# Order of the four matmuls per weight chunk: high, high, low, low becomes high, low, high, low

## What was changed

In mode F the low pass of m = 0 is issued right after the high pass of m = 0, and likewise for m = 1. The operands, the flags, the number of passes and the semaphore behind the last pass stay as they are.

```diff
                             if stage.mode == "F":
                                 for m in range(2):
+                                    out = acc[:, 2 * (g % 2) + m, :]
                                     cols = slice(c * 2 * P + m * P, c * 2 * P + (m + 1) * P)
 
-                                    pe.matmul(acc[:, 2 * (g % 2) + m, :], w_h[:, cols], pair[:, :, kc, :], start=begin,
-                                              stop=False, skip_group_check=True)
-                                for m in range(2):
-                                    cols = slice(c * 2 * P + m * P, c * 2 * P + (m + 1) * P)
-                                    mm = pe.matmul(acc[:, 2 * (g % 2) + m, 0:T], w_l[:, cols], pair[:, 0, kc, :], start=False,
-                                                   stop=end, skip_group_check=True)
+                                    pe.matmul(out, w_h[:, cols], pair[:, :, kc, :], start=begin, stop=False,
+                                              skip_group_check=True)
+                                    mm = pe.matmul(out[:, 0:T], w_l[:, cols], pair[:, 0, kc, :], start=False, stop=end,
+                                                   skip_group_check=True)
```

## What the kernel has to compute

```python
proj = xm @ w_in                                   # even layer, 2048 -> 7184
u, v, z = jnp.split(xm @ w_in, 3, axis=-1)         # odd layer, 2048 -> 6144
x_lat = layer_norm(DEEPNORM_ALPHA * x_lat + g_l * (y_l @ w_out_odd[j]), ...)
# decoder layer: w_in, two projections, mix_out, attention, ffn_up (2048 -> 11264), ffn_down (5632 -> 2048)
```

## The kernel as it stood

| | before |
|---|---|
| time, median of three runs | 3332.36 us (3332.22 to 3334.05) |
| profiled execution: time, span | 3332.36 us, 3330.6 us |
| busy: TensorE matmul, weight load | 3123.8 us (94%), 2683.1 us (81%) |
| busy: VectorE, ScalarE | 2212.4 us (66%), 1625.4 us (49%) |
| mean granted TensorE clock | 0.970 |
| granted clock in 450 to 460, 1500 to 1540, 2600 to 2640 us | 1.00 in each (2.4 GHz) |
| passes H (L688) and L (L692), each | 4864 + 1280 + 704 = 6848, in 3424 chunks |

### One profiled run, no edit

The page is one execution under the profiler, slowest core; times in us unless marked ns, Lnnn a source line. Parts: engine busy times, 40 slices in busy tenths (PEclk is TensorE's granted clock), DMA queues, the critical chain, the costliest instruction groups (busy, mean ns, idle before and its releaser), DMA issues.

```text
span 3330.6 us, 45891 instructions
## 1 busy us (share of the span) xinstructions
PE 3123.8 (94%) x16880; PEld 2683.1 (81%) x16880; DVE 2212.4 (66%) x2661; ACT 1625.4 (49%) x1886; POOL 58.4 (2%) x52
## 2 busy tenths in 40 slices
PE   6999898999979998799999989999998999999997
PEld 5888787788858887588788878888787888888886
DVE  6666877677866877755665785466546677666544
ACT  5554444245543455543454665444434556555433
POOL 0000330000000000000000000000000000000000
PEclk8999999999989999899999999999999999999999
DMA  6886758287836874354455545556344555555653
GB/s 237 319 334 218 253 198 290 81 282 274 289 117 202 292 242 166 114 196 144 157 188 188 180 142 189 190 184 239 120 142 144 195 189 183 189 192 181 195 189 126
DMA packets 179517, 662.04 MB, mean 199 GB/s; under 512 B 20005, under 2 KB 20389, under 8 KB 178217
## 3 DMA queue, kind: packets, MB, share of 16 engines
q1 hardware_dynamic: 177704, 655.89, 58.1%
q10 hardware_dynamic: 1664, 4.19, 0.3%
HBM read 653.71 MB, written 6.29 MB: 198 GB/s over the span
## 4 chain that ended last, share of the span: by engine, by line
PE 83%; DVE 9%; ACT 3%; DVEq 2%; issue 1%; DMA 1%; ACTq 0%; SPq 0%
PE acc L688 44%; PE acc L692 22%; PE acc L699 4%; PE acc L700 4%; PE acc L701 4%; DVE w_lo L1717 2%; ACT w_hi L1154 1%; PE msc L646 1%; PE msc L648 1%; DVE gate_ratio L2472 1%; PE msc L798 0%; PE acc L850 0%; PE msc L1052 0%; DVE mod_raw L1728 0%; PE msc L1072 0%
## 5 line engine op out<-in xcount | busy, mean ns | idle before, releaser
L1717 DVE TENSOR_TENSOR w_lo<-raw,w_hi 128x1024 fp32r<-128x1024 f32 x1020 | 1243.3, 1228 | 738.2 <-ACT w_hi L1154 729.8
L688 PE MATMUL acc<-a_pair,w_hi 128*128 128x512 f32 x4864 | 1551.1, 400 | 51.2 <-DVE a_pair L1894 20.2
L1154 ACT CAST w_hi<-raw 128x1024 fp32r<-128x1024 f32 x1020 | 1063.4, 1049 | 961.0 <-PE acc L692 706.8
L692 PEld LDWEIGHTS acc<-a_pair,w_lo 128*128 128x128 f32 x4864 | 923.3, 190 | 219.2
L692 PE MATMUL acc<-a_pair,w_lo 128*128 128x256 f32 x4864 | 963.3, 280 | 0.0
L688 PEld LDWEIGHTS acc<-a_pair,w_hi 128*128 128x128 f32 x4864 | 753.1, 191 | 59.9 <-issue 35.0
L688 PE MATMUL acc<-b_pair,w_hi 128*128 128x512 f32 x1280 | 402.3, 396 | 2.4 <-DVE b_pair L2545 2.4
L692 PEld LDWEIGHTS acc<-b_pair,w_lo 128*128 128x128 f32 x1280 | 240.4, 188 | 56.8
L699 PE MATMUL acc<-w_hi,a_pair 128*128 128x512 f32 x640 | 254.1, 397 | 24.6 <-DVE w_lo L1717 13.5
L1185 ACT COPY halves_b<-acc 128x512 f32<-128x512 f32 x200 | 117.2, 586 | 311.7 <-PE acc L692 311.7
L700 PE MATMUL acc<-w_hi,a_pair 128*128 128x512 f32 x640 | 252.5, 395 | 0.0
(11 more groups left out here) (319 smaller groups left out, 1976.5 us busy)
## 6 DMA issues: line engine op xcount, KB each, us to landing
raw<-in_w_ffn_up SPq DMA_DIRECT2D x176, 512.0 KB, 4.2
mod_raw<-in_w_mod SPq DMA_DIRECT2D x128, 512.0 KB, 4.7
raw<-in_w_ffn_down SPq DMA_DIRECT2D x88, 512.0 KB, 3.7
ada_raw<-in_w_ada SPq DMA_DIRECT2D x64, 512.0 KB, 5.9
raw<-in_w_xa_k SPq DMA_DIRECT2D x32, 512.0 KB, 5.0
raw<-in_w_xa_v SPq DMA_DIRECT2D x32, 512.0 KB, 4.9
raw<-in_w_k SPq DMA_DIRECT2D x32, 512.0 KB, 4.4
raw<-in_w_v SPq DMA_DIRECT2D x32, 512.0 KB, 5.0
```

What stands on the lines that cost most here:

```text
L688: pe.matmul(acc[:, 2 * (g % 2) + m, :], w_h[:, cols], pair[:, :, kc, :], start=begin, stop=False, skip_group_check=True)
L692: mm = pe.matmul(acc[:, 2 * (g % 2) + m, 0:T], w_l[:, cols], pair[:, 0, kc, :], start=False, stop=end, skip_group_check=True)
L1154: nc.scalar.copy(w_hi[:, slot], source).then_inc(hi_done, 1)
L1717: vec.tensor_tensor(w_lo[:, slot], source, w_hi[:, slot].bitcast(F32), ALU.subtract).then_inc(lo_done, 1)
```

## Expected

TensorE's matmul passes were taken to set the end. A chunk was to go from 0.696 to 0.698 us, some 4 us over 3424 chunks; the prediction stated no measurable change, 3334 us, range 3316 to 3354.

## Timing with the edit

New time over old: 1.0052, so slower.

The changed kernel took 3350.89 us (median of five, 3348.26 to 3351.74) against 3332.42 us: ratio 1.0052, 95% interval 1.0037 to 1.0066. It is slower by half a per cent.

The account below looks back on a forecast made before the run.

Parts of the forecast that it names:

- TensorE sets the end: Whole kernel: the chain of waits that ended last lies 44% and 22% on the two reordered matmul lines.
- The step from one pass to the next has a price: Matmul passes of a chunk: long-short plus short-long is 0.349 us, so the new chunk takes 0.698 us against 0.696.
- the sum: One chunk's matmul passes: long-short plus short-long is 0.696 - 0.3475 = 0.349 us, counted twice after the change.
- The forecast of no change: Whole kernel: no measurable change, 3334 us; chance of same 0.53.
- Returning to the bank that was just written has no price: Short pass into the bank its long pass has just written: given no price.
- The way to slower: Short-to-long step in the new order: 0.121 us instead of near 0.099, chunk 0.729 us, kernel about 3445; slower chance 0.25.
- The way to faster: Alternating passes hide a load that two short ones in a row do not: 4 ns per chunk, 3319 us; faster chance 0.22.

## Looking back

### Why the time fell in the range and the direction was missed

Main cause: alternating a long pass (H, 512 columns) with a short one (L, 256) lets TensorE's stream run in either of two cycles, 693.3 ns per chunk of four passes or 706.7 ns, where the order long, long, short, short always gave 696.7 ns. Per chunk that is 3.4 ns won or 10.0 ns lost, and in all seven executions of the changed kernel more was lost than won: 1315 of 3424 chunks were slow in an execution of 3340.5 us, 1720 in one of 3348.3 us. All chunks quick would be near 3321 us and all slow near 3367 us (estimates from these prices); for the median of 3350.9 us the same prices ask for some 2250 slow chunks, but that execution has no trace.

Point by point:

- *TensorE sets the end, and a change per chunk reaches it.* Right. The matmul lines keep 44% and 22% of the chain, and passes per window went up or down while PE was busy throughout.
- *The step from one pass to the next has a price that depends only on these two passes, so a chunk long-short-long-short costs twice what is left of the old chunk without its long-long and its short-short step: 698 ns, some 4 us in all.* This is the step that failed. In the quick cycle a long and a short pass together take 346.7 ns, in the slow one 353.3 ns on average, and the sum had 349. No price of neighbours can give two values to the same sequence; the stream keeps a state over many passes, and a single long-long-short-short chunk could turn it in the kernel where the first chunk of each group had that order (0.694 us ahead of it, 0.707 us behind it). The forecast of no change came from this sum; the time rose by 0.52%. Better readings would not have saved it: in the reordered stages of the kernel before, the steps are 232.9 ns (long-long), 233.3 (long-short), 114.6 (short-short) and 115.8 (short-long), and these too give 698 ns. The prediction had read long-long and short-short in other stages, 226.5 and 121 ns; that the two errors cancel in the sum, 347.5 ns either way, was luck. Its own sum gives 3336 us, where it stated 3334.
- *Returning to the bank that was just written has no price.* Right. With the order H0 L0 L1 H1, which keeps such a return and has no alternation, a chunk took 697.1 ns on average, with no quick or slow stretch, and the kernel 1.0006 times the time before (0.9996 to 1.0015). With alternation but other banks (H0 L1 H1 L0) the two cycles were there and the ratio was 1.0039 (1.0025 to 1.0053).
- *The way to slower: short to long would cost 121 ns instead of 99, 3445 us.* The direction came, the mechanism did not. Short to long takes 115 to 117 ns on average in either cycle, and took 116 before; 99 was the rest of two differences of numbers rounded to 10 ns, with the long-long and short-short steps of other stages taken off. The slow cycle has its surplus mostly on the step from long to short, 236 ns on average against 231.
- *The way to faster: alternation hides a load.* Half right in size: the quick cycle gains 3.4 ns a chunk where 4 was named, and holds in some stretches only. That it is the weight load that is hidden was not tried.
- *Range 3316 to 3354 us.* It holds the time, near its upper end, by luck: no term of the sum leads to 18 us more. The 10 ns of a slow chunk on every one of 3424 chunks would be 34 us, and it fell on part of them.

Executions differ because stretches change sides. Two traces of the changed kernel, 7.8 us apart in span, have three of five long stretches on different sides; and with the new order in the two feed-forward stages alone, one program took 3327 us in one execution and 3342 to 3344 us in four others. What decides the side at the start of a stretch, and what in TensorE the state is, stays open. The traces show only that a break in the stream (two chunks of 845 and 805 ns at 1677 us) or one chunk in another order can turn it, and that neither does so each time: in the kernel with the order H0 L1 H1 L0, a chunk long-long-short-short turned the stream in 137 of 140 readable cases between groups of 16 chunks, but in two of seven between groups of 44.

### To carry to other kernels

On a stream of matmuls with a weight load each, the order of passes of unequal length is not neutral, and its price can't be added up from pairs of neighbours: time the very sequence, over several executions, and read the number of passes per window in several stretches, not in one. Pairing equal lengths (long, long, short, short) gave one steady rate here; strict alternation was quicker by half a per cent where it ran well and slower by one and a half where it did not. Where a profiled execution and the timed ones differ by more than their scatter, look for stretches that run at two rates.

### What was not expected of the hardware

- At half clock only one rate shows. In the trace with long and short passes alternating in the feed-forward stages alone, the first passes of the feed-forward stage are at half clock (granted clock 0.50, 1.2 GHz):

```profile
2560.00:2571.00 11.00, 4.26 (x11) 3.10 (x12) 8.72 (x16) 3.57 (x6) 0.00 (x0) 0.50 0.00 0
```

and the timeline there has a long and a short pass in 0.64 us, just 768 columns at 1.2 GHz:

```profile
2569.96 0.63 PE L689 MATMUL acc<-a_pair,w_hi 128*128 128x512 f32 x1
2570.39 0.41 PE L692 MATMUL acc<-a_pair,w_lo 128*128 128x256 f32 x1
2570.60 0.63 PE L689 MATMUL acc<-a_pair,w_hi 128*128 128x512 f32 x1
```

  In the first trace of the changed kernel, too, the chunks of four passes at half clock with no wait in them take 1280 or 1281 ns, twice 0.64 us. At 2.4 GHz a pass costs 13 ns above its columns in the quick cycle (346.7 - 320 for two) and 17 ns in the slow one. The Trainium skill, "TensorE: Matmul & The Clock Gate", section "Wait — 56ns, not 53.3ns?", describes a fixed cost per matmul that shows only at the higher clock; the trace agrees on that, but where the Trainium skill puts it at about 2.5 ns, the smallest here is 13 ns, with a weight load for every pass, and the measurement decides.
- The Trainium skill, "TensorE: Matmul & The Clock Gate", section "Back-to-back issue gap", says that in a stream of weight loads and matmuls the spacing is set by both. No run here separates the two, so whether the loads carry the extra 13 to 17 ns is not shown.
